# RWKV own-token operands on VectorE and ScalarE alone: fused tap products, shifted exponentials

**Profiler page.** How to read it: one execution, slowest core, us unless ns; L and a number is a source line. 1 busy time by engine, 2 the same in 40 slices (tenths; PEclk the granted TensorE clock), 3 DMA queues, 4 the chain that set the end, 5 groups by cost and what they waited for, 6 DMA issues and landing times. The chain is left out here.

```text
span 1497.9 us, 25380 instructions; the slowest of 8 cores (1482.0 to 1497.9 us)
## 1 busy us (share of the span) xinstructions
PE 1234.0 (82%) x10352; PEld 826.3 (55%) x10352; DVE 869.4 (58%) x1879; ACT 289.6 (19%) x552; POOL 520.6 (35%) x526
## 2 busy tenths in 40 slices
PE   6579999998788427888886797899897969888885
PEld 4579999996677426888786777232221212222221
DVE  2586621556589886777725245564746475756441
ACT  4210121122385432222210331010000000000000
POOL 0400000000000622777302033656665655656651
PEclk9599999997798759999997998688898989999998
DMA  9625410120443100000014449999999999999993
GB/s 291 220 100 196 161 67 29 58 77 22 149 170 103 51 1 3 3 4 4 3 65 127 142 122 291 302 328 311 325 310 332 319 332 287 331 322 326 328 336 125
DMA packets 74482, 264.78 MB, mean 177 GB/s; under 512 B 12212, under 2 KB 14836, under 8 KB 70400
## 3 DMA queue, kind: packets, MB, share of 16 engines
q0 software_dynamic: 52832, 200.83, 40.9%
q1 hardware_dynamic: 20528, 62.05, 12.4%
q10 hardware_dynamic: 1008, 0.30, 0.1%
HBM read 261.92 MB, written 1.23 MB: 176 GB/s over the span
## 5 line engine op out<-in xcount | busy, mean ns | idle before, releaser
L2163 PE MATMUL pe_acc<-pe_v,pe_ws 128*32 128x512 f32 (+2 forms) x704 | 359.4, 641 | 10.7 <-DMA pe_v<-in_peer_v,pe_idxT 4.1
L2383 DVE SCALAR_TENSOR_TENSOR pe_p<-pe_u,pe_xb 128x1024 f32<-128x1024 f32 (+1 forms) x176 | 214.0, 1221 | 240.5 <-issue 154.3
L2056 POOL DMA_INDIRECT pe_u<-in_peer_u,pe_idxT x176 | 174.5, 991 | 151.1 <-DVE pe_p L2383 80.1
L2056 POOL DMA_INDIRECT pe_v<-in_peer_v,pe_idxT x176 | 164.6, 935 | 87.0 <-issue 41.8
L2163 PEld LDWEIGHTS pe_acc<-pe_v,pe_ws 128*32 128x32 f32 (+2 forms) x704 | 64.6, 111 | 207.7 <-issue 207.3
L2133 PE MATMUL pe_xb<-pe_xs,pe_one 128*128 128x512 f32 (+1 forms) x352 | 139.4, 480 | 22.5 <-DVE pe_p L2383 16.4
L2133 PEld LDWEIGHTS pe_xb<-pe_xs,pe_one 128*128 128x128 f32 (+1 forms) x352 | 57.0, 204 | 171.0 <-DVE pe_p L2383 87.6
L1077 POOL TENSOR_TENSOR oo_rc<-narrow,op_rw_cols 128x768 f32<-128x768 f32 x1 | 2.2, 2182 | 326.3 <-POOLq L96 326.3
L142 PE MATMUL wp_ps<-h_hi,wp_wh 128*128 128x372 f32 (+1 forms) x216 | 74.7, 346 | 12.5 <-DVE wp_wl L357 6.7
L997 PE MATMUL nf_ps<-h_own,nf_w 128*128 128x194 f32 x336 | 64.7, 354 | 12.1 <-ACT narrow L962 12.1
L142 PE MATMUL wp_ps<-h_lo,wp_wh 128*128 128x372 f32 (+1 forms) x216 | 73.1, 338 | 0.0
(11 more groups left out here) (429 smaller groups left out, 2477.2 us busy)
## 6 DMA issues: line engine op xcount, KB each, us to landing
md_w<-in_ada_w POOLq DMA_DIRECT2D x17, 1024.0 KB
nf_w<-in_w_narrow SPq DMA_DIRECT2D x21, 512.0 KB, 3.6
ps_w<-in_peer_wq SPq DMA_DIRECT2D x16, 512.0 KB, 7.0
raw<-in_w_qkv SPq DMA_DIRECT2D x6, 1024.0 KB, 5.3
wp_w<-in_w_wide SPq DMA_DIRECT2D x9, 512.0 KB
wide<-in_xT SPq DMA_DIRECT2D x8, 559.0 KB, 7.2
md_lent<-in_ada_w SPq DMA_DIRECT2D x4, 1024.0 KB
mg_wb<-in_w_br SPq DMA_DIRECT2D x8, 512.0 KB, 4.3
```

The lines of the kernel that those rows point to most:

```text
L2056: pool.indirect_dma_start(out=to[0:rows(n)], out_offset=None, in_=table, in_offset=bass.IndirectOffsetOnAxis(ap=idxT[0:rows(n), n:n + 1], ...
L2163: mm = MM(acc[b * BATCH:b * BATCH + size(b), at], wsel[group_of[m] % 2][0:rows(m), i, 0:size(b)], vb[m % NV][0:rows(m), at], start=(k % ST ...
L2383: V.scalar_tensor_tensor(prod[n % 2][0:r], ub[n % NU][0:r], 1.0, xb[n % 2][0:r], ALU.mult, ALU.mult, accum_out=dots[0:r, n:n + 1]).then_in ...
```

**Starting point.**

- time, median of 3 runs: 1511.44 us (1505.69 to 1521.38)
- the profiled execution, its own time: 1499.63 us
- its span, slowest core (3): 1497.9 us; the cores span 1482.0 to 1497.9 us
- VectorE (DVE) busy: 869.4 us (58%)
- TensorE (PE) busy: 1234.0 us (82%)
- ScalarE (ACT) busy: 289.6 us (19%)
- GpSimd (POOL) busy: 520.6 us (35%)
- operands of the own tokens, in the span: 498.37 us (first load issued) to 547.60 us (first product of the scan)

**Computes.**

```python
rkv = centred_dwconv(jnp.concatenate([wr, wk, wv], axis=-1), lp['rwkv_conv'])   # three taps a channel
...
kk = heads(k * lp['rwkv_k_k'].astype(f32))
kk = kk * lax.rsqrt(jnp.sum(kk * kk, axis=-1, keepdims=True) + 1e-12)
for d in range(2):
    w_log = -jax.nn.softplus(-(lp['rwkv_w0'][d] + jnp.tanh(dw) @ lp['rwkv_w2'][d])) - 0.5
    decay = jnp.exp(-jnp.exp(w_log))
    a = jax.nn.sigmoid(lp['rwkv_a0'][d] + da @ lp['rwkv_a2'][d])
    kd = k * (1.0 + (a - 1.0) * lp['rwkv_k_a'].astype(f32))
    # the scan over the tokens, forward (d = 0) and backward (d = 1), reads r, decay, kd, v, kk, a
...
bonus = jnp.sum(heads(r) * heads(k) * lp['rwkv_r_k'].astype(f32), axis=-1, keepdims=True)
```

**Modification.** GpSimd no longer takes part. ScalarE makes the product with the middle tap of all three convolutions, one instruction for each pair of heads; VectorE adds the left and right taps with a fused multiply-add for each pair of heads (24 of them). The products with k_k, r_k and k_a and the norm become instructions for each pair with the channel's constant as a scalar operand. The exclusive sums are gone: where exp of an exclusive sum was read, the column next to it of the exponential of the inclusive sum is read, and for the first column of each chunk a small exponential of the chunk's offset. `falling` is exp(-sum), `rising` exp(+sum). The bonus product of TensorE comes after the gate products of the second direction.

```diff
-def short_conv(eng, link, out, tmp, x, lefts, rights, taps):
-
-    eng.tensor_tensor(out, x, taps[1], ALU.mult)
-    for side, tap in ((lefts, taps[0]), (rights, taps[2])):
-        for at, src in side:
-            ins = eng.tensor_tensor(tmp[:, :, at], src, tap[:, :, at], ALU.mult)
-        link(ins)
-        ins = eng.tensor_tensor(out, out, tmp, ALU.add)
-        if side is lefts:
-            link(ins)
-    return ins
-
...
         shape = [P, PAIRS, OWN]
-        rc, kc, kk, sq, rkk, sw, a, cum, u2, kd, tv = (
-            sb("oo_" + x, shape) for x in ("rc", "kc", "kk", "sq", "rkk", "sw", "a", "cum", "u2", "kd", "tv"))
-        eR = rkk
+        rc, kc, kk, sq, rkk, sw, a, cum, falling, rising, kd = (
+            sb("oo_" + x, shape) for x in ("rc", "kc", "kk", "sq", "rkk", "sw", "a", "cum", "falling", "rising", "kd"))
         silu = sb("oo_silu", [P, PAIRS, OWN_W])
-        small = sb("oo_small", [P, PAIRS * OWN_CH])
+        small, at_start = sb("oo_small", [P, PAIRS * OWN_CH]), sb("oo_start", [P, 2, PAIRS * OWN_CH])
         zw, za, n2 = (pb("oo_" + x, [P, PAIRS, 256]) for x in ("zw", "za", "n2"))
...
-        col = lambda n: over(cols[:, :, n], shape)
-
-        def conv(eng, link, out, tmp, x, q):
-            return short_conv(eng, link, out, tmp, x[:, :, 1:1 + OWN], [(slice(0, OWN), x[:, :, 0:OWN])],
-                              [(slice(0, OWN), x[:, :, 2:2 + OWN])], [col(3 * q + t) for t in range(3)])
...
+        convs = ((kc, wide[:, WK:WK + PAIRS, 0:OWN_W], 1), (rc, narrow[:, WR:WR + PAIRS, :], 0),
+                 (ov, wide[:, WV:WV + PAIRS, 0:OWN_W], 2))
 
         with nc.Block() as block:
 
@@ -1115,50 +1098,55 @@
             def _(sp):
                 load_ahead(sp, next_s, ahead)
 
-            @block.gpsimd
-            def _(pool):
-                link = linker(pool, linkp_s)
-                conv(nc.gpsimd, link, rc[:], tv[:], narrow[:, WR:WR + PAIRS, :], 0).then_inc(rc_s, 1)
-                pool.wait_ge(rc_s, 1)
-                conv(nc.gpsimd, link, ov[:], tv[:], wide[:, WV:WV + PAIRS, 0:OWN_W], 2).then_inc(v_s, 1)
-
             @block.scalar
             def _(act):
                 A = nc.scalar.activation
+
+                def middle(n):
+
+                    out, x, q = convs[n]
+                    for j in range(PAIRS):
+                        A(out[:, j, :], x[:, j, 1:1 + OWN], ACT.Copy, scale=cols[:, j, 3 * q + 1:3 * q + 2]).then_inc(middle_s, 1)
+
+                def gate(r, which):
+                    z, z_s, out, first, s = ((zw, zw_s, sw, 9, sw_s), (za, za_s, a, 11, a_s))[which]
+                    act.wait_ge(z_s, r + 1)
+                    for j in range(PAIRS):
+                        ins = A(out[:, j, :], z[:, j, 0:OWN], ACT.Sigmoid, bias=cols[:, j, first + r:first + r + 1])
+                    ins.then_inc(s, 1)
+
+                middle(0)
                 A(lora[0:HD, :], wide[0:HD, DWDA, 1:1 + OWN], ACT.Tanh).then_inc(lora_s, 1)
                 A(lora[HD:P, :], wide[HD:P, DWDA, 1:1 + OWN], ACT.Copy).then_inc(lora_s, 1)
+                middle(1)
+                gate(0, 0)
+                gate(0, 1)
+                for j in range(PAIRS):
+                    act.wait_ge(kc_s, j + 1)
+                    ins = A(sq[:, j, :], kc[:, j, :], ACT.Square, scale=cols[:, j, 13:14])
+                ins.then_inc(sqr_s, 1)
+                middle(2)
                 act.wait_ge(init_s, 1)
-
-                def gates(r):
-                    for z, z_s, out, first, s in ((zw, zw_s, sw, 9, sw_s), (za, za_s, a, 11, a_s)):
-                        act.wait_ge(z_s, r + 1)
-                        for j in range(PAIRS):
-                            ins = A(out[:, j, :], z[:, j, 0:OWN], ACT.Sigmoid, bias=cols[:, j, first + r:first + r + 1])
-                        ins.then_inc(s, 1)
-
-                gates(0)
-                act.wait_ge(kkr_s, 1)
-                A(sq[:], kk[:], ACT.Square).then_inc(sqr_s, 1)
                 act.wait_ge(n2_s, 1)
                 A(sq[:], n2[:, :, 0:OWN], ACT.Ln, bias=eps[:, 0:1]).then_inc(norm_s, 1)
                 act.wait_ge(norm_s, 1)
                 A(sq[:], sq[:], ACT.Exp, scale=-0.5).then_inc(norm_s, 1)
                 for r in range(2):
-                    act.wait_ge(u_s, r + 1)
+                    act.wait_ge(cum_s, r + 1)
+                    if r:
+                        act.wait_ge(done_s, 1)
                     last = cum[:].rearrange("p j (c t) -> p j c t", t=CH)[:, :, :, CH - 1]
+                    A(falling[:], cum[:], ACT.Exp, scale=-DECAY).then_inc(e_s, 1)
+                    for n, scale in enumerate((-DECAY, DECAY)):
+                        A(at_start[:, n, :], small[:], ACT.Exp, scale=scale).then_inc(e_s, 1)
+                    A(rising[:], cum[:], ACT.Exp, scale=DECAY).then_inc(e_s, 1)
                     A(og[:, :, r, :], last, ACT.Exp, scale=-DECAY).then_inc(e_s, 1)
-
                     if r == 0:
-                        act.wait_ge(bon_s, 1)
-                    A(eR[:], (cum, u2)[r][:], ACT.Exp, scale=(-DECAY, DECAY)[r]).then_inc(e_s, 1)
-                    act.wait_ge(e_s, 4 * r + 2)
-                    A(u2[:], u2[:], ACT.Exp, scale=-DECAY).then_inc(e_s, 1)
-                    A(cum[:], cum[:], ACT.Exp, scale=DECAY).then_inc(e_s, 1)
-                    if r == 0:
-                        act.wait_ge(done_s, 1)
-                        gates(1)
+                        gate(1, 0)
                         A(silu[:], narrow[:, RG:RG + PAIRS, :], ACT.Sigmoid).then_inc(open_s, 1)
                         A(narrow[:, DG:NARROW, :], narrow[:, DG:NARROW, :], ACT.Sigmoid).then_inc(open_s, 1)
+                        act.wait_ge(done_s, 1)
+                        gate(1, 1)
                 act.wait_ge(open_s, 2)
 
             @block.tensor
@@ -1179,52 +1167,86 @@
                 for j in range(PAIRS):
                     mm = MM(n2[:, j, 0:OWN], blk[:], sq[:, j, :], start=True, stop=True)
                 mm.then_inc(n2_s, 1)
+                gates(1)
                 pe.wait_ge(rkk_s, 1)
                 pe.wait_ge(norm_s, 1)
                 for j in range(PAIRS):
                     mm = MM(bn[:, j, 0:OWN], blk[:], rkk[:, j, :], start=True, stop=True)
                 mm.then_inc(bon_s, 1)
-                gates(1)
 
             @block.vector
             def _(dve):
                 V = nc.vector
-                TT = V.tensor_tensor
+                TT, STT = V.tensor_tensor, V.scalar_tensor_tensor
                 link = linker(dve, link_s)
+                col = lambda j, n: cols[:, j, n:n + 1]
+
+                def sides(n, done_s=None):
+
+                    out, x, q = convs[n]
+                    for tap, at in ((0, 0), (2, 2)):
+                        for j in range(PAIRS):
+                            if tap == 0:
+                                dve.wait_ge(middle_s, n * PAIRS + j + 1)
+                            ins = STT(out[:, j, :], x[:, j, at:at + OWN], col(j, 3 * q + tap), out[:, j, :], ALU.mult, ALU.add)
+                            if tap and done_s is not None:
+                                ins.then_inc(done_s, 1)
+                            elif tap == 0 or j == PAIRS - 1:
+                                link(ins, PAIRS - 1 if tap == 0 and j < PAIRS - 1 else 0)
+
                 V.memset(eps[:], 1e-12).then_inc(init_s, 1)
                 link(V.tensor_scalar(omka[:], cols[:, :, 14], -1.0, 1.0, ALU.mult, ALU.add))
-                link(conv(V, link, kc[:], u2[:], wide[:, WK:WK + PAIRS, 0:OWN_W], 1))
-                TT(kk[:], kc[:], col(13), ALU.mult).then_inc(kkr_s, 1)
-                dve.wait_ge(rc_s, 1)
-                link(TT(rkk[:], rc[:], col(15), ALU.mult))
-                TT(rkk[:], rkk[:], kc[:], ALU.mult).then_inc(rkk_s, 1)
+                sides(0, kc_s)
+                sides(1)
+                dve.wait_ge(kc_s, PAIRS)
+                for j in range(PAIRS):
+                    ins = STT(rkk[:, j, :], rc[:, j, :], col(j, 15), kc[:, j, :], ALU.mult, ALU.mult)
+                ins.then_inc(rkk_s, 1)
                 flat = lambda t: t[:].rearrange("p j t -> p (j t)")
+                chunks = lambda v: v.rearrange("p j (c t) -> p j c t", t=CH)
+                later, starts = slice(1, CH), slice(0, 1)
+
+                def scale_by_next(out, x, e, n):
+
+                    TT(chunks(out)[:, :, :, later], chunks(x)[:, :, :, later], chunks(e)[:, :, :, 0:CH - 1], ALU.mult)
+                    first = at_start[:, n, :].rearrange("p (j c) -> p j c", j=PAIRS).unsqueeze(3)
+                    return TT(chunks(out)[:, :, :, starts], chunks(x)[:, :, :, starts], first, ALU.mult)
+
                 for r in range(2):
                     dve.wait_ge(sw_s, r + 1)
+                    if r:
+                        dve.wait_ge(e_s, 5)
                     link(V.tensor_tensor_scan(flat(cum), flat(reset), flat(sw), 0.0, ALU.mult, ALU.add))
                     c3 = flat(cum).rearrange("p (c t) -> p c t", t=CH)
```

(52 more changed lines are left out.)

**Forecast.** VectorE was taken to bound the own-operand stage: 32 us of its work plus about 3.5 us of waits gives about 35.5 us instead of 48, some 12.5 us less. Predicted 1499 us, 8 times in 10 between 1486 and 1508.

**Outcome.** The kernel now needs 1.1% less time.

The changed kernel takes 1488.12 us (median of 4 runs, 1485.53 to 1489.0), the kernel before 1508.57 us (4 runs, 1498.25 to 1521.38). The ratio is 0.9887, with a 95% interval of 0.986 to 0.9913: about 17 us, between 13 and 21 us. Disturbed runs, where one die shows a lower clock or the time lies over 1.5% above the fastest of its kernel, are left out of every ratio; here that is the one of 1521.38 us, so the ratio gives less than the 20 us between the two medians.

What follows compares the result with a forecast made beforehand.

Steps and rivals of the forecast that it cites:

- Contention, forecast from equal shapes: Own-operand stage, first 24 us: GpSimd beside VectorE slows it, subtraction 2.44 us against 0.96 for an equal-shaped product later.
- The sum for VectorE, 32 us: Own-operand stage after the change: VectorE's products, scalings, scans, centring, outputs, bonus and gate add up to 32 us.
- The fused piece of 192 columns: VectorE in the own-operand stage: one fused piece estimated at 0.33 us, from 1.15 us for 896 columns and ScalarE pieces.
- the 24 side products: Fused VectorE passes for the convolutions' outer taps in the own-operand stage, put at 8.0 us.
- the eight scalings of a: VectorE instructions scaling a in the own-operand stage, put at 2.0 us.
- the scaled outputs: Eight scaled outputs on VectorE with their four strided first columns, put at 7.9 us.
- The prediction's list of what leaves VectorE: Own-operand stage: middle taps (to ScalarE), three separate adds, two full-width products and both subtractions leave VectorE.
- The waits, 3.5 us: VectorE waiting for ScalarE's first middle taps, the norm with table loads, and exponentials after the gates: about 3.5 us.
- ScalarE has slack: Own-operand stage: ScalarE has room to take the convolutions' middle taps from VectorE; no separate size given.
- Nearly all of the stage's saving at the end: A barrier ends the stage and later stages follow in series, so nearly all of some 12.5 us reaches the end.
- the chance of 0.59 for a change within 1%: Whole kernel time: within 1% 0.59, against 0.36 for faster by over 1% and 0.05 for slower by over 1%.
- The way to a slower kernel: Own-operand stage: ScalarE becomes the chain, narrow VectorE pieces cost nearer 0.6 us, run ends at 1515 us; slower-by-over-1% chance 0.05.

**Why the prediction was right in the stage and short of the whole.**

The main cause of the measured time, 1488.12 us after 1508.57: VectorE bounds the stage of the own operands, and it was blocked for 13.1 us of its 45.9 busy us by the ten GpSimd instructions beside it. The change takes these ten away and does the same convolutions in fused passes that need less VectorE time than the blocking had cost. The stage falls from 49.2 to 37.6 us, and that is what reaches the end. With all three convolutions on VectorE in the old form and GpSimd idle the stage took 45.7 us: 3.5 of the 11.6 us come from moving the work, the rest from the form of the VectorE work. Most of the gain needs GpSimd idle: with its ten instructions put beside the changed kernel the stage took 47.4 us, only 1.8 us less than before.

- **Contention, forecast from equal shapes.** The prediction read VectorE's 2.44 against 0.96 us for the same subtraction as GpSimd's doing. Right: with GpSimd's work taken out of the old kernel, the same VectorE instructions took 32.84 us instead of 45.92; with the ten instructions put beside the changed kernel, 45.41 instead of 32.20. The Trainium skill, SBUF — State Buffer, section Who interferes with whom, says that a VectorE instruction with two inputs in SBUF contends with a GpSimd instruction that reads SBUF, and that the ports they share are an exclusive lock. By that rule, the trace agrees: VectorE's products ended about one product's length, 0.82 us, after a GpSimd instruction, and the loss was 1.3 us for each GpSimd instruction whether the VectorE pieces had 768 or 192 columns.
- **The sum for VectorE, 32 us.** Measured 32.2, partly by errors that cancel. The fused piece of 192 columns was put at 0.33 us and takes 0.36, so the 24 side products took 8.5 us for 8.0, and the eight scalings of a took 2.6 us for 2.0; the scaled outputs took 7.4 us for 7.9 (each from its start to the next start), and the remaining terms are within 0.2 us. The prediction's list of what leaves VectorE is off, though no term of the sum rests on it: four separate adds leave it and not three, and of the middle taps only that of k was on VectorE.
- **The waits, 3.5 us.** The term that was mis-sized. Measured, 5.4 us of the stage are not VectorE's work: 3.56 for the norm, 0.33 for the first middle tap, none for the exponentials, and 1.5 for the end of the stage and small gaps, which the sum had no term for. So the stage took 37.6 us and not 35.5. With the stage before taken as 48 us, where the prediction's own bounds give 48.7 and the measured one is 49.2, the saving was forecast as 12.5 us and is 11.6.
- **"ScalarE has slack" for the middle taps.** Wrong as a gain. ScalarE is 27.2 us busy of 37.6, but in the first direction the chain of its gates and squares, TensorE's sums and the norm with its table loads ends last. With the middle taps on VectorE instead the stage took 36.5 us.
- **Nearly all of the stage's saving at the end.** Right, as far as the interval tells: with twelve idle products at the end of the stage the changed kernel took 1.0001 (0.996 to 1.0042) of the time before.
- **The time, 1499 us, and the chance of 0.59 for a change within 1%.** The time came within the range of 1486 to 1508 us, but near its low end, and the ratio of 0.9887 lies just past 1%, though its interval reaches to 0.9913. The forecast subtracted the stage's saving alone from one median of three. Beside the stage's 11.6 us, the mean span is 2.1 us shorter in the scan and 0.7 us in the rest. The scan's 2.1 us are not explained: the changed kernel with GpSimd's work put back has 228.0 us there with a long stage, the old kernel without GpSimd 230.6 us with a short one, and the changed kernel with the exclusive sums put back 230.4 us, so they do not follow the length of the stage and may be scatter. The rest of the 17 us lies inside the interval, whose near end is 13 us.
- **The way to a slower kernel.** It needed narrow pieces at 0.6 us and ScalarE as the chain. The pieces took 0.36 us; ScalarE did become the chain, for 3.9 us.

**What to carry to other kernels.**

Work on GpSimd isn't free when VectorE bounds the stage: price each GpSimd instruction as the time that VectorE stands still beside it (here 1.3 us for 128x768, against 0.93 us for doing it on VectorE), and look for equal shapes with unequal lengths in the timeline. Shorter VectorE pieces do not lessen the loss: each GpSimd instruction held one VectorE instruction, and ten cost 13.2 us beside 192 columns as they had cost 13.1 us beside 768. Before moving work to an engine because its busy share is low, look whether its chain ends last just there; work placed ahead of an existing wait is free on the engine that waits, up to the length of the wait.

**What the runs showed of the hardware that was not expected.**

- The loss beside GpSimd goes by instruction and not by size: the eight fused pieces of k in the changed kernel took 13.36 us together with GpSimd beside them and 2.90 us without. GpSimd fared the other way: its ten instructions took 23.2 us beside VectorE's full-width products and 16.05 us beside the short pieces.
- A VectorE instruction on 12 columns with a single tensor input was held as well: the timeline of the kernel before, core 3, shows 1.26 us for it while GpSimd computes, and 0.17 us for the same one later. In both rows the input is the last column of each chunk.

```profile
518.62 1.26 DVE L1206 TENSOR_SCALAR oo_small<-oo_cum 128x12 f32<-128x12 f32 x1
...
535.01 0.17 DVE L1206 TENSOR_SCALAR oo_small<-oo_cum 128x12 f32<-128x12 f32 x1
```
